# Weight blocks of the next stage loaded ahead of the barrier, into buffers shared by all stages

**Profile.** The page is one execution under the profiler, slowest core; times in us unless marked ns, Lnnn a source line. Parts: engine busy times, 40 slices in busy tenths (PEclk is TensorE's granted clock), DMA queues, the critical chain, the costliest instruction groups (busy, mean ns, idle before and its releaser), DMA issues.

```text
span 2977.4 us, 41333 instructions; the slowest of 8 cores (2930.1 to 2977.4 us)
## 1 busy us (share of the span) xinstructions
PE 2121.3 (71%) x13225; PEld 1289.1 (43%) x13225; DVE 888.2 (30%) x1451; ACT 756.6 (25%) x1478; POOL 626.4 (21%) x607
## 2 busy tenths in 40 slices
PE   3995689747697589568974769749774599128496
PEld 2553367623353355336752345325342477114253
DVE  2113355412221211345541222111244352212211
ACT  2113633312111111363331311111234242002211
POOL 1112222223111111222222311111222222313211
PEclk9997789878799799788987979969887797559798
DMA  9904100071960990420016195098231200253880
GB/s 186 115 10 59 22 4 1 7 93 15 152 82 22 175 122 1 59 26 1 1 14 89 20 152 75 29 173 110 35 45 42 38 1 5 71 99 43 128 106 36
DMA packets 254810, 183.49 MB, mean 62 GB/s; under 512 B 12675, under 2 KB 227715, under 8 KB 254438
## 3 DMA queue, kind: packets, MB, share of 16 engines
q0 software_dynamic: 237056, 149.04, 38.7%
q1 hardware_dynamic: 17542, 31.80, 3.3%
HBM read 315.90 MB, written 15.91 MB: 111 GB/s over the span
## 4 chain that ended last, share of the span: by engine, by line
PE 59%; DMA 19%; issue 6%; DVE 6%; ACT 5%; POOL 2%; DVEq 0%; SPq 0%; ACTq 0%; POOLq 0%
PE ps L549 11%; PE ps L531 10%; PE ps L536 9%; DMA arena<-w_up 7%; PE ps L682 4%; PE ps L1000 4%; PE ps L988 4%; DMA arena<-w_fm 3%; PE ps L993 3%; PE ps L1156 2%; PE ps L1160 2%; DMA arena<-w_down 2%; DMA y_p<-arena 1%; PE ps L459 1%; PE ps L848 1%
## 5 line engine op out<-in xcount | busy, mean ns | idle before, releaser
L531 PE MATMUL ps<-arena 128*128 128x512 bf16 (+2 forms) x2112 | 577.4, 325 | 90.3 <-DMA arena<-w_up 76.5
L536 PE MATMUL ps<-arena 128*128 128x512 bf16 (+2 forms) x2112 | 577.1, 323 | 4.1 <-DMA arena<-w_up 4.1
L549 PE MATMUL ps<-arena 128*128 128x512 bf16 x1496 | 340.6, 379 | 0.0
L542 DVE TENSOR_TENSOR arena<-ps,arena 128x512 bf16<-128x512 f32 (+2 forms) x264 | 141.4, 536 | 646.1 <-PE ps L536 408.5
L531 PEld LDWEIGHTS ps<-arena 128*128 128x128 bf16 x2112 | 207.4, 100 | 241.7 <-issue 116.9
L540 ACT ACTIVATE arena<-ps 128x512 bf16<-128x512 f32 (+2 forms) x264 | 124.4, 474 | 635.3 <-PE ps L531 544.8
L536 PEld LDWEIGHTS ps<-arena 128*128 128x128 bf16 x2112 | 206.4, 99 | 148.8 <-issue 15.2
L682 PE MATMUL ps<-arena 128*128 128x512 bf16 (+2 forms) x1008 | 216.0, 360 | 66.0 <-ACT arena L693 36.3
L232 POOL DMA_DIRECT2D arena<-w_up x132 | 117.8, 895 | 599.4 <-PE ps L536 240.4
L459 PE MATMUL ps<-arena 128*128 128x128 bf16 x408 | 58.0, 307 | 260.7 <-DVE arena L454 260.6
L1156 PE MATMUL ps<-arena 128*128 128x512 bf16 (+2 forms) x384 | 121.8, 340 | 159.4 <-DMA arena<-w_bb 158.9
(11 more groups left out here) (199 smaller groups left out, 2988.8 us busy)
## 6 DMA issues: line engine op xcount, KB each, us to landing
arena<-w_up POOLq DMA_DIRECT2D x132, 512.0 KB, 9.4
arena<-w_fm POOLq DMA_DIRECT2D x54, 512.0 KB, 6.6
arena<-w_down POOLq DMA_DIRECT2D x12, 1536.0 KB, 22.9
arena<-w_down POOLq DMA_DIRECT2D x12, 1280.0 KB, 32.4
arena<-x_p SPq DMA_DIRECT2D x16, 512.0 KB
y_p<-arena SPq DMA_DIRECT2D x16, 512.0 KB
arena<-w_o POOLq DMA_DIRECT2D x3, 2048.0 KB, 22.3
nd_s<-arena SPq DMA_DIRECT2D x4, 1024.0 KB
```

What stands on the lines that cost most here:

```text
L531: k.op('pe', lambda e, c=c, s=s, jj=jj, o=o, n=n, bg=bg: e.matmul(psb(bg, n), lhsT=wg[s][:, c, jj * 128:(jj + 1) * 128], rhs=hT[:, c, o:o ...
L536: k.op('pe', lambda e, c=c, s=s, jj=jj, o=o, n=n, bu=bu: e.matmul(psb(bu, n), lhsT=wu[s][:, c, jj * 128:(jj + 1) * 128], rhs=hT[:, c, o:o ...
L542: k.op('dve', lambda e, bu=bu, n=n, o=o, j=j, ss_=ss_: e.tensor_tensor(out=actT[:, j, o:o + n], in0=psb(bu, n), in1=sg[ss_][:, 0:n], op=AL ...
L549: k.op('pe', lambda e, t=t, hh=hh, j=j, banks=banks: e.matmul(psb(banks[hh]), lhsT=actT[:, j, t * 128:(t + 1) * 128], rhs=wd[:, j, hh * 51 ...
```

**Old kernel.**

| what | value |
|---|---|
| time, median of 3 runs | 3024.63 us (2969.97 to 3072.17) |
| time of the profiled execution | 2978.95 us |
| its span on the slowest core | 2977.4 us |
| TensorE busy | 2121.3 us (71%) |
| VectorE / ScalarE / GpSimd busy | 888.2 / 756.6 / 626.4 us |
| Pool transfer queue | 149.04 MB, 38.7% of 16 engines |
| shares of the chain that ended last | TensorE 59%, DMA 19%, issue 6%, VectorE 6%, ScalarE 5% |
| mean granted TensorE clock, 8 cores | 0.846 to 0.854 |

**Reference program.**

```python
def decoder_layer(x, ...):
    x = x + 0.5 * rms_norm(swiglu_ffn(rms_norm(x, ffn1_norm_pre), ffn1_w_up, ffn1_w_down), ffn1_norm_post)
    m, nk, nv, nc, ns = parallel_mixers(rms_norm(x, mix_norm_pre), w_in, ...)
    x = x + rms_norm(m, mix_norm_post)
    x = x + 0.5 * rms_norm(swiglu_ffn(rms_norm(x, ffn2_norm_pre), ffn2_w_up, ffn2_w_down), ffn2_norm_post)
    return x, nk, nv, nc, ns

def swiglu_ffn(x, w_up, w_down):
    gate, up = jnp.split(x @ w_up, 2, axis=-1)
    return (jax.nn.silu(gate) * up) @ w_down

def parallel_mixers(h, w_in, ...):
    qa, ka, va, qkvb, zb, ab, bb, ga, gb = split_columns(h @ w_in)
    oa, new_k, new_v = swa_prompt(...) or swa_sample(...)        # window 128, 8 heads, 2 kv heads
    xb, new_conv = causal_short_conv(qkvb, conv_buf, conv_w)
    ob, new_s = gated_delta_chunked(qb, kb, vb, g, beta, s0)     # 4 heads, 128 x 128 state
    merged = sigmoid(ga) * (oa @ w_branch_a) + sigmoid(gb) * (ob @ w_branch_b)
    return merged @ w_out, new_k, new_v, new_conv, new_s
```

**Patch.** Six weight buffers `WS` of 8 x 256 bf16 are allocated once and used by all stages. While a stage still runs, transfers for the next are issued: two blocks of w_up (2 x 2 MB read) at the end of m3 for feed-forward 2 and at the end of feed-forward 2 for the next third's feed-forward 1; two blocks of w_fm at the end of feed-forward 1; the first block of each of the four m3 weights in m2. The m3 branch weights `wa` and `wb` of even and odd blocks become the two halves of one buffer with one tracker each.

To make room in the decode tile of m2, the float32 state buffer lies over the two cache buffers, the bf16 copy of the state over the transposed keys, and the masked operand `Zk` is made by two small copies on VectorE into a buffer cleared once, instead of a product over 2048 columns on GpSimd. The copy of the state goes from GpSimd to ScalarE. A switch `MIXP` for bf16 powers of the inverse is added; it is off. Some cost figures that the scheduler uses are set anew.

```diff
+    WS = [A.alloc([8, 256], BF16) for _ in range(6)]
+    WSB = [Buf('ws%d' % i) for i in range(6)]
...
+    def ffn_wload(which, fb):
+        s = fb % 3
+        wup = w_up[which]
+        k.dma('pool', WS[2 * s], wup[:, fb * 256:(fb + 1) * 256].rearrange("(c p) n -> p c n", p=128), writes=[WSB[2 * s]])
+        k.dma('pool', WS[2 * s + 1], wup[:, DFF + fb * 256:DFF + (fb + 1) * 256].rearrange("(c p) n -> p c n", p=128),
+              writes=[WSB[2 * s + 1]])
...
+            if fb >= pre:
+                ffn_wload(which, fb)
...
+    def m3_wload(blk):
+        s = blk % 2
+        k.dma('pool', WS[s], w_fm[:, FM_GA + blk * 256:FM_GA + (blk + 1) * 256].rearrange("(c p) n -> p c n", p=128),
+              writes=[WSB[s]])
+        k.dma('pool', WS[2 + s], w_fm[:, FM_GB + blk * 256:FM_GB + (blk + 1) * 256].rearrange("(c p) n -> p c n", p=128),
+              writes=[WSB[2 + s]])
+        k.dma('pool', WS[4][:, 4 * s:4 * s + 4, :], w_ba[:, blk * 256:(blk + 1) * 256].rearrange("(c p) n -> p c n", p=128),
+              writes=[WSB[4]], nbytes=1 << 19)
+        k.dma('pool', WS[5][:, 4 * s:4 * s + 4, :], w_bb[:, blk * 256:(blk + 1) * 256].rearrange("(c p) n -> p c n", p=128),
+              writes=[WSB[5]], nbytes=1 << 19)
...
+            Sst = A.alloc([16, 128], F32)
+            ckcv = Sst.rearrange("p b n -> p (b n)").bitcast(BF16).rearrange("p (b x) -> p b x", x=256)
+            ck = ckcv[:, :, 0:128]
+            cv = ckcv[:, :, 128:256]
...
+            Ssb = kcT
...
+                k.dma('sp', Sst, st_delta[:, h].rearrange("b d e -> d b e"), writes=[SstB] + ckB2 + cvB2)
+                k.op('act', lambda e: e.copy(out=Ssb, in_=Sst), reads=[SstB], writes=[SsbB], n=2048)
...
+        for blk_ in range(pre3):
+            m3_wload(blk_)
         k.barrier()
         A.release(m2)
...
-                            reads=[wsB[s]] + tb(obB, o, n), writes=[PB[b0 + 3]])
+                            reads=[WSB[5]] + tb(obB, o, n), writes=[PB[b0 + 3]])
...
+        for fb_ in range(next_ffn_pre):
+            ffn_wload(1, fb_)
         A.release(m0)
...
+            ffn(nt, 0, pre=(2 * PF if t0 > 0 else 0))
+        if stop_after != 'ffn1':
+            for b_ in range(2 * PF):
+                m1_wload(b_)
         k.barrier()
         if stop_after != 'ffn1':
-            mixer(nt, npt, has_s, t0)
+            mixer(nt, npt, has_s, t0, pre1=2 * PF, pre3=PF, next_ffn_pre=(2 * PF if not skip_ffn else 0))
             k.barrier()
             if not skip_ffn:
-                ffn(nt, 1)
+                ffn(nt, 1, pre=2 * PF)
+                if not has_s:
+                    for fb_ in range(2 * PF):
+                        ffn_wload(0, fb_)
             k.barrier()
```

More of the change, by code:

```diff
@@ L492, in make_post, with ffn @@
         return post
-    def ffn(nt, which):
+    def ffn_wload(which, fb):
[4 more added lines that the diff above has]
+              writes=[WSB[2 * s + 1]])
+    def ffn(nt, which, pre=0):
         T = nt * 128
@@ L505, in ffn @@
         NWB = 3
[L506 to L509, removed]
+        wg = [WS[2 * i] for i in range(NWB)]
+        wu = [WS[2 * i + 1] for i in range(NWB)]
+        wgB = [WSB[2 * i] for i in range(NWB)]
+        wuB = [WSB[2 * i + 1] for i in range(NWB)]
         sg = [A.alloc([512], BF16) for _ in range(2)]
@@ L519, in ffn @@
             s = fb % NWB
-            k.dma('pool', wg[s], wup[:, fb * 256:(fb + 1) * 256].rearrange("(c p) n -> p c n", p=128), writes=[wgB[s]])
-            k.dma('pool', wu[s], wup[:, DFF + fb * 256:DFF + (fb + 1) * 256].rearrange("(c p) n -> p c n", p=128),
-                  writes=[wuB[s]])
+            if fb >= pre:
+                ffn_wload(which, fb)
             for jj in range(2):
@@ L558, in build_nc, with m1_wload, mixer @@
     ISQ = 128 ** -0.5
-    def mixer(nt, npt, has_s, t0):
+    def m1_wload(blk):
+        s = blk % 3
+        wcols = min(256, 2688 - blk * 256)
+        k.dma('pool', WS[s][:, :, 0:wcols], w_fm[:, blk * 256:blk * 256 + wcols].rearrange("(c p) n -> p c n", p=128),
+              writes=[WSB[s]])
+    def m3_wload(blk):
+        s = blk % 2
+        k.dma('pool', WS[s], w_fm[:, FM_GA + blk * 256:FM_GA + (blk + 1) * 256].rearrange("(c p) n -> p c n", p=128),
+              writes=[WSB[s]])
+        k.dma('pool', WS[2 + s], w_fm[:, FM_GB + blk * 256:FM_GB + (blk + 1) * 256].rearrange("(c p) n -> p c n", p=128),
[4 more added lines that the diff above has]
+              writes=[WSB[5]], nbytes=1 << 19)
+    def mixer(nt, npt, has_s, t0, pre1=0, pre3=0, next_ffn_pre=0):
         T = nt * 128
@@ L594, in mixer @@
         NWB = 3
-        wblk = [A.alloc([8, 256], BF16) for _ in range(NWB)]
-        wblkB = [Buf() for _ in range(NWB)]
+        wblk = [WS[i] for i in range(NWB)]
+        wblkB = [WSB[i] for i in range(NWB)]
         st = [A.alloc([3 + NTMAX * 128], F32) for _ in range(2)]
@@ L670, in mixer @@
             s = blk % NWB
[L671 to L674, removed]
+            if ci % 2 == 0 and blk >= pre1:
+                m1_wload(blk)
             wv = wblk[s][:, :, (ci % 2) * 128:(ci % 2) * 128 + 128]
@@ L786, in mixer @@
         if has_s:
-            ck = A.alloc([16, 128], BF16)
-            cv = A.alloc([16, 128], BF16)
+            Sst = A.alloc([16, 128], F32)
+            ckcv = Sst.rearrange("p b n -> p (b n)").bitcast(BF16).rearrange("p (b x) -> p b x", x=256)
+            ck = ckcv[:, :, 0:128]
+            cv = ckcv[:, :, 128:256]
             kcT = A.alloc([16, 128], BF16)
-            ckB, cvB_, kcTB = Buf(), Buf(), Buf()
-            cmb = A.alloc([16, 128], BF16)
-            cmbB = Buf()
+            kcTB = Buf()
             ckB2, cvB2 = [Buf(), Buf()], [Buf(), Buf()]
@@ L798, in mixer @@
                       writes=[cvB2[hf]], nbytes=1 << 19)
-            k.dma('pool', cmb, colmask_d[:, :, :], writes=[cmbB])
-            Sst = A.alloc([16, 128], F32)
-            Ssb = A.alloc([16, 128], BF16)
+            Ssb = kcT
             Zk = A.alloc([16, 128], BF16)
             kdm = A.alloc([16, 128], BF16)
-            SstB, SsbB, ZkB, kdmB = Buf(), Buf(), Buf(), Buf()
+            SstB, SsbB, ZkB, kdmB = Buf(), kcTB, Buf(), Buf()
+            k.op('pool', lambda e: e.memset(Zk, 0.0), writes=[ZkB], n=2048)
         Ug = A.alloc([4, 128], F32)
@@ L830, in mixer @@
          otmpB) = [Buf() for _ in range(19)]
+        MIXP = 1 if 'X' in DBG else 0
+        if MIXP:
+            Pb = [A.alloc([4, 128], BF16) for _ in range(2)]
+            Ptb = [A.alloc([4, 128], BF16) for _ in range(2)]
+            Yb = A.alloc([4, 128], BF16)
+        else:
+            Pb = Ptb = [None, None]
+            Yb = None
+        PbB, PtbB, YbB = [Buf(), Buf()], [Buf(), Buf()], Buf()
         NPAR = 1 if has_s else 2
@@ L989, in dn_prep @@
                         ps[:, 3, h * 128:(h + 1) * 128], lhsT=Pcur[:, h, :], rhs=Ptcur[:, h, :], start=True, stop=True),
-                        reads=[PcurB, PtcurB], writes=[PB[3]])
+                        reads=[PcurB, PtcurB], writes=[PB[3]], n=128, c=(0.27 if (lvl <= 2 or not MIXP) else 0.11))
                 if lvl <= 5:
@@ L994, in dn_prep @@
                             ps[:, 4, h * 128:(h + 1) * 128], lhsT=Ptcur[:, h, :], rhs=Pcur[:, h, :], start=True, stop=True),
-                            reads=[PcurB, PtcurB], writes=[PB[4]])
-                k.op('act', lambda e, w=w: e.copy(out=Ptw[w], in_=bank4(3)), reads=[PB[3]], writes=[PtwB[w]])
-                if lvl <= 5:
-                    k.op('dve', lambda e, w=w: e.tensor_copy(out=Pw[w], in_=bank4(4)), reads=[PB[4]], writes=[PwB[w]])
+                            reads=[PcurB, PtcurB], writes=[PB[4]], n=128, c=(0.27 if (lvl <= 2 or not MIXP) else 0.11))
@@ new lines, in dn_prep @@
+                if lvl < 2 or MIXP == 0:
+                    dPt, dPtB, dP, dPB = Ptw[w], PtwB[w], Pw[w], PwB[w]
+                else:
+                    dPt, dPtB, dP, dPB = Ptb[w], PtbB[w], Pb[w], PbB[w]
+                k.op('act', lambda e, dPt=dPt: e.copy(out=dPt, in_=bank4(3)), reads=[PB[3]], writes=[dPtB], n=512)
+                if lvl <= 5:
+                    k.op('dve', lambda e, dP=dP: e.tensor_copy(out=dP, in_=bank4(4)), reads=[PB[4]], writes=[dPB], n=512)
+                if lvl < 2 or MIXP == 0:
+                    yr, yrB = Yw[yi], YwB[yi]
+                else:
+                    yr, yrB = Yb, YbB
@@ L999, in dn_prep @@
                 for h in range(4):
-                    k.op('pe', lambda e, h=h, w=w, yi=yi: e.matmul(
-                        ps[:, 5, h * 128:(h + 1) * 128], lhsT=Ptw[w][:, h, :], rhs=Yw[yi][:, h, :], start=True, stop=True),
-                        reads=[PtwB[w], YwB[yi]], writes=[PB[5]])
+                    k.op('pe', lambda e, h=h, dPt=dPt, yr=yr: e.matmul(
+                        ps[:, 5, h * 128:(h + 1) * 128], lhsT=dPt[:, h, :], rhs=yr[:, h, :], start=True, stop=True),
+                        reads=[dPtB, yrB], writes=[PB[5]], n=128, c=(0.27 if (lvl < 2 or not MIXP) else 0.11))
@@ L1003, in dn_prep @@
```

(39 more changed lines are left out.)

**Outcome.** The kernel now needs 6.0% less time.

The changed kernel takes 0.9403 of the time before, with a 95% interval of 0.937 to 0.9435. The median of its 9 runs is 2799.97 us; the profiled execution took 2798.93 us. Of a time before of about 2975 us the ratio makes 178 us.

What follows compares the result with a forecast made beforehand. The prediction took TensorE to bound the kernel (71% busy), with idle or slow-clock stage starts after barriers. It summed 95 + 85 - 5 = 175 us off 2970 to 3025 us and predicted 2830 us, range 2765 to 2905 us.

Steps and rivals of the forecast that it cites:

- The merge stage: Block 0's branch weights load during the recurrence, ending the wait behind the barrier: about 120 us in three thirds, net about 95.
- The give-back of 5 to 10 us per third: Merge stage: block 1's branch weights may load only after block 0's matmuls, as both buffer halves share one tracker.
- The feed-forward: Five of six stages get two w_up blocks in advance: about 85 us off in all.
- The wait part: Feed-forward start: about 13 us of waiting for w_up saved in each of five stages.
- few us of earlier full clock: Feed-forward start: TensorE reaches its full clock earlier, a few us in each of five stages, beside the 13 us.
- over 20 us of transfer: Feed-forward start: 2 x 2 MB less in the queue is over 20 us, more than the wait of 12 to 17 us.
- The input projection, about 0: Input projection: it hardly waits for weights, so loading them ahead gains about 0.
- The decode recurrence: First state load, now after decode attention, may enter the chain (7.13 us); lighter masking was off it; cost about 5 us.
- The way to "not faster": Branch loads cost about 15 us at nine block changes, feed-forward waits for later weights: near 3030 us; 0.09 within 2%, 0.03 slower.

**Why the number was right and half of the reason was not.**

The gain of 178 us has two causes of about the same size, and only one of them is the prefetch. About half comes from a side effect in the merge stage (branch projections, gates and output projection): the four weights of a block no longer share one dependency tracker, so their loads no longer wait for each other. In the kernel before, that edit alone gave 0.9665 of the time (0.9642 to 0.9689), about 100 us; undone in the changed kernel, with all prefetching kept, it took back 85 us (2886.01 us). The loads ahead of the barriers are worth as much: with all of them taken out the changed kernel gained about 70 us, 108 us less; 68 us of them are in five feed-forward stages, 22 to 29 us in the merge stage. The other edits of the change cost about 30 us, which is why 100 and 108 us do not add up: without prefetch the changed kernel gained 70 us, the kernel before with the trackers alone 100. The traces put 17 of the 30 us in the decode recurrence, and a run with a tracker for each half of the branch buffers puts 12 there.

- **The total.** Forecast were 175 us off and 2830 us; measured were 178 us off and 2799.97 us. The forecast started from a time between 2970 and 3025 us; from the 2975 us by which the ratio goes, its sum gives the measured time to the microsecond. That is luck: the merge stage gave more than its term, the feed-forward less, and the decode recurrence cost more.
- **The merge stage: cause wrong, size too small.** The forecast was 95 us net from loading the first block during the recurrence. The mixer (input projection, recurrence and merge stage of all thirds) gained 101 us, of which the merge stage itself about 118, since the recurrence lost 17; but 80 of the 101 were still there with every prefetch taken out. The step that failed is that loading the first block ahead makes the wait of about 40 us behind the barrier go and so gives 120 us in three thirds: that wait was read as the time that the weights need. It was mostly the work of the shared tracker: the four loads of a block went out one after the other, each only when the one before had landed, and the first matmul waited for the last. With own trackers alone the waits for these weights fell from 158.9 to 52.8 us. With the shared tracker put back and the first block still loaded ahead, the wait behind the barrier did go, but 85.0 us of waits stood before the later blocks, and the mixer kept only 23 us of its gain. GpSimd, which issues these loads, showed this before the change, in idle times ended by another weight's landing (14.81 us for a branch weight behind a block of gate weights).
- **The give-back of 5 to 10 us per third** for the tracker that the two halves of a branch buffer share was right, at its lower end. The branch waits left in the trace are 13.1 + 2.7 us, 5.3 us per third, and with a tracker for each half the mixer was 12 us shorter and the kernel took 2784.23 us. So the change brought a coarse tracker in at one place while it took a worse one out at another.
- **The feed-forward: right in kind, too large.** 85 us were forecast, 17 in each of five stages, 13 of them for the wait on w_up; 68 us came, 13.6 in each. The wait part was right: by the medians of the cores TensorE waited 67 us for w_up in these five stages before and 6 us after. In the first third's second feed-forward TensorE waited 14.7 us on w_up, all in one wait of a gate matmul, and the stage became 15 us shorter on the slowest core. The "few us of earlier full clock" on top are the term that was too large; the granted clock around the old wait did rise, from 0.87 (779 to 830 us, part of it at the 1.2 GHz level) to 1.00, the 2.4 GHz level (738 to 790 us), but beyond the 61 us of waits only 7 us are left for it in all five stages, where 20 were forecast. The forecast also took two blocks for over 20 us of transfer; in the bytes by which the profile counts its rates they are four transfers of 512 KB, 14 to 17 us at the 147 to 125 GB/s of those stretches, about the wait itself. With one block ahead instead of two the stages kept 42 of 68 us, so the gain grows with the bytes moved ahead.
- **The input projection, about 0:** right. From the end of the feed-forward to the first matmul of the recurrence this stage took 148.3, 147.7 and 187.9 us in the three thirds before and 148.6, 147.9 and 187.6 us after (medians of the cores), and as long with its loads ahead taken out (148.9, 148.0, 186.9).
- **The decode recurrence: right in kind, too small.** 5 us were forecast for a first state load that enters the chain; it did (6.24 us). But the stage went from 291.6 to 308.3 us (medians of the cores), 17 us: about 11 on four cores and 22 on the other four. On those four TensorE's mean granted clock from the stage's start to that load was 0.80 to 0.81, on the others 0.86 to 0.87; core 4, for one, stayed at the 1.2 GHz level (0.50) in the 35 us from 2326 us, with TensorE busy 33.6 of them, where core 2 had 0.74 in the same part of the stage. Why is open, and no run took the decode edits back alone.
- **The way to "not faster"**, branch-weight loads exposed at nine block changes, did not come: these waits are 5.3 us in each third.

The Trainium skill, page "DMA: Bandwidth & Descriptors", section "Rules for kernel authors", advises to issue a transfer early, compute, and wait on its semaphore late. The traces agree: early issue took w_up's wait on the gate matmuls from 76.5 to 18.0 us, and in the merge stage four loads issued within 4 us, not each after the landing of the one before, took the waits from 158.9 to 52.8 us.

**What to carry to other kernels.**

Look at why a load is issued when it is before hiding it. Where the engine that issues the transfers sits idle until another transfer of the same block lands, the loads are put in a row by bookkeeping, and one tracker for each buffer can be worth as much as a prefetch (100 us here, nine changed lines). Busy DMA engines do not rule this out: here they were full with loads that were needed later. A prefetch across a barrier paid where TensorE waited for weights in a stage full of transfers (68 us in the feed-forward); it paid nothing in the input projection, whose matmuls waited for no weights before. When a change packs buffers, give the halves trackers of their own (12 us here). And compare stages over all cores: for the decode recurrence the slowest core of each trace shows a loss of 5 us, the medians show 17.

**What was unexpected of the hardware.**

In three profiled executions a pair of neighbouring cores of a die had a lower granted clock in the first feed-forward stage, and ended it 26 to 32 us later than the others. In the kernel with one block ahead this is core 4 against core 3, at 120 to 200 us (length, then busy time of TensorE, its weight load, VectorE, ScalarE and GpSimd, then granted clock, DMA share, GB/s):

```profile
120.00:200.00 80.00, 79.38 (x389) 42.82 (x394) 12.75 (x24) 10.79 (x22) 7.01 (x8) 0.81 0.52 56
```

```profile
120.00:200.00 80.00, 80.00 (x454) 44.25 (x453) 15.24 (x29) 14.62 (x32) 11.68 (x10) 1.00 0.45 54
```

TensorE was busy nearly all the time on both and got through 389 and 454 matmuls. Cores 4 and 5 had 0.81, which is neither of the two levels of 1.2 and 2.4 GHz, cores 6 and 7 of the same die 1.00; in the kernel without prefetch it was cores 2 and 3, in the kernel before with own trackers cores 4 and 5 again. The Trainium skill, page "TensorE: Matmul & The Clock Gate", section "Seeing it yourself", describes a current limit of 13/16 of the clock (81.2 %) that takes a whole die; the level agrees with these rows, the whole die does not. In the changed kernel all eight cores had 1.00 in this stretch. Such a stage lengthens the slowest core of a run by as much as the prefetch in the merge stage is worth, so the stages were compared by medians of the cores.
